# State-space layer: another order of VectorE's work for the group mean, the second skip and the gate

**Trace summary.** The page is one execution under the profiler, slowest core; times in us unless marked ns, Lnnn a source line. Parts: engine busy times, 40 slices in busy tenths (PEclk is TensorE's granted clock), DMA queues, the critical chain, the costliest instruction groups (busy, mean ns, idle before and its releaser), DMA issues.

```text
span 2610.8 us, 36297 instructions
## 1 busy us (share of the span) xinstructions
PE 2537.3 (97%) x15056; PEld 2169.7 (83%) x15056; DVE 1165.8 (45%) x1672; ACT 980.8 (38%) x1500; POOL 1023.5 (39%) x759
## 2 busy tenths in 40 slices
PE   7999999999999999899999899999999999999999
PEld 5777777777777787899999899999996667788887
DVE  5454453065445423789899533211235554412211
ACT  4333333343333333444444433222335554423321
POOL 4445444434444443233333245444433010544443
PEclk9999999999999999999999999999999999999999
DMA  4233333323333332222222133233222000333332
GB/s 141 92 95 105 91 94 100 93 75 98 102 91 96 105 96 67 63 66 64 67 62 61 58 89 100 87 91 96 88 71 70 17 25 17 91 103 97 89 97 89
DMA packets 61268, 215.55 MB, mean 83 GB/s; under 512 B 8176, under 2 KB 8560, under 8 KB 61104
## 3 DMA queue, kind: packets, MB, share of 16 engines
q1 hardware_dynamic: 57248, 202.05, 26.1%
q10 hardware_dynamic: 3856, 11.18, 1.3%
HBM read 211.10 MB, written 2.10 MB: 82 GB/s over the span
## 4 chain that ended last, share of the span: by engine, by line
PE 85%; DVE 10%; issue 3%; ACT 2%; DMA 0%; POOL 0%; DVEq 0%; ACTq 0%
PE psum L397 74%; PE psum L491 1%; PE psum L501 1%; PE psum L1040 1%; DVE sb_mix_lo L2205 1%; DVE sb_xs L2076 1%; PE psum L1008 1%; PE psum L643 1%; PE psum L409 1%; PE psum L1006 1%; DVE sb_lift L2048 1%; DVE sb_ct L2076 1%; PE psum L985 0%; DVE sb_top L2502 0%; DVE sb_rinv L1695 0%
## 5 line engine op out<-in xcount | busy, mean ns | idle before, releaser
L370 POOL TENSOR_TENSOR sb_w_lo<-sb_w_raw,sb_w_hi 128x512 fp32r<-128x512 f32 x754 | 1022.3, 1379 | 1564.5 <-ACT sb_w_hi L1168 1564.2
L397 PE MATMUL psum<-sb_h_hi,sb_w_hi 128*128 128x512 f32 (+1 forms) x2648 | 813.6, 349 | 34.1 <-DVE sb_h_lo L1704 20.5
L397 PE MATMUL psum<-sb_h_lo,sb_w_hi 128*128 128x512 f32 (+1 forms) x2648 | 791.9, 340 | 0.0
L397 PE MATMUL psum<-sb_h_hi,sb_w_lo 128*128 128x512 f32 (+1 forms) x2648 | 788.9, 339 | 0.0
L1168 ACT ACTIVATE sb_w_hi<-sb_w_raw 128x1024 fp32r<-128x1024 f32 x377 | 395.6, 1054 | 622.1 <-PE psum L397 454.0
L397 PEld LDWEIGHTS psum<-sb_h_hi,sb_w_hi 128*128 128x128 f32 x2648 | 456.3, 189 | 106.5 <-issue 25.7
L397 PEld LDWEIGHTS psum<-sb_h_lo,sb_w_hi 128*128 128x128 f32 x2648 | 455.3, 189 | 60.0 <-issue 4.1
L397 PEld LDWEIGHTS psum<-sb_h_hi,sb_w_lo 128*128 128x128 f32 x2648 | 455.3, 189 | 56.2
L397 PE MATMUL psum<-sb_mix_hi,sb_w_hi 128*128 128x264 f32 (+1 forms) x1424 | 415.4, 337 | 13.9 <-POOL sb_w_lo L370 5.8
L397 PE MATMUL psum<-sb_mix_lo,sb_w_hi 128*128 128x264 f32 (+1 forms) x1424 | 410.9, 334 | 0.0
L397 PE MATMUL psum<-sb_mix_hi,sb_w_lo 128*128 128x264 f32 (+1 forms) x1424 | 409.6, 333 | 0.0
(11 more groups left out here) (290 smaller groups left out, 2334.7 us busy)
## 6 DMA issues: line engine op xcount, KB each, us to landing
sb_w_raw<-in_weights SPq DMA_DIRECT2D x377, 512.0 KB, 3.6
sb_decay<-in_decay ACTq DMA_DIRECT2D x16, 640.0 KB, 3.9
sb_resid<-in_x SPq DMA_DIRECT2D x4, 512.0 KB, 9.2
out<-sb_resid SPq DMA_DIRECT2D x8, 256.0 KB, 2.1
sb_s<-in_positions ACTq DMA_DIRECT2D x1, 256.0 KB, 8.1
sb_cols<-in_cols ACTq DMA_DIRECT2D x1, 158.5 KB, 4.3
sb_table<-in_rope_table ACTq DMA_DIRECT2D x1, 132.0 KB, 3.1
sb_ones<-in_ones ACTq DMA_DIRECT2D x1, 64.0 KB, 5.4
```

What stands on the lines that cost most here:

```text
L370: low = e.tensor_tensor(g.w_lo[:, u % 4, at], g.w_raw[:, u % 2, at], g.w_hi[:, u % 4, at].bitcast(F32), ALU.subtract)
L397: mm = e.matmul(g.psum[0:m, at + b, 0:wd], w[:, slot, P * i:P * i + m], xs[:, tile, c:c + wd], start=first and n == 0, stop=last and n == 2)
```

**Timings so far.**

| | us |
|---|---|
| median of 3 runs | 2613.96 |
| lowest, highest | 2611.17, 2616.41 |
| the profiled execution, its span | 2612.58, 2610.8 |
| TensorE busy | 2537.3 (97%) |
| VectorE busy | 1165.8 (45%) |
| ScalarE busy | 980.8 (38%) |
| GpSimd busy | 1023.5 (39%) |
| 1284 to 1342 us of the span (within the groups): TensorE, VectorE busy | 57.04, 51.89 of 58 |

**Reference program.**

```python
zxbcdt = h @ w_in
z, xbc, dt = jnp.split(zxbcdt, [...], axis=-1)
xbc = jax.nn.silu(causal_depthwise_conv_2(xbc, conv_w, conv_b))
xs, b_in, c_in = jnp.split(xbc, [...], axis=-1)
...
cb = jnp.einsum('bclgn,bcsgn->bcgls', c_c, b_c)
y_diag = jnp.einsum('bcgjls,bcsgjp->bclgjp', cb[:, :, :, None] * decay, xdt)
states = jnp.einsum('bclgn,bclgjp->bcgjpn', b_c, xdt * decay_to_end[..., None])
... # scan of the states over the chunks gives prev
y_off = jnp.einsum('bclgn,bcgjpn->bclgjp', c_c, prev) * decay_from_start[..., None]
y = (y_diag + y_off).reshape(bsz, n_chunks * SSD_CHUNK, SSD_D_INNER)[:, pad:]
y = y + xs.astype(f32) * jnp.repeat(d_skip.astype(f32), SSD_HEAD_DIM)
g = (y * jax.nn.silu(z.astype(f32))).reshape(bsz, L, SSD_GROUPS, SSD_D_INNER // SSD_GROUPS)
g = g * lax.rsqrt(jnp.mean(g * g, axis=-1, keepdims=True) + EPS)
g = g.reshape(bsz, L, SSD_D_INNER) * norm_g.astype(f32)
return g.astype(h.dtype) @ w_out
```

**Change tried.** Three instructions or pairs change their place on VectorE; nothing is added or left out. The group mean goes between the multiply with the decay and the skip that follows it; the second skip of a group goes ahead of the fourth lift; the gate goes ahead of both gated outputs.

```diff
@@ dve_ssd_state_y
     e.wait_ge(S["c_state"], n)
     e.wait_ge(S["decay1"], n)
     e.tensor_tensor(cdec, cdec, g.flat(4 * 512 + 248 + Q, L - Q), ALU.mult).then_inc(S["state_y"], 1)
+    if grp and c == 0:
+        dve_ssd_mean(g, e, grp - 1, 2)
     e.wait_ge(S["state_y"], n)
     e.wait_ge(S["silu"], 4 * grp + 3 + c)
     if grp >= 2:
@@ dve_ssd_setup
     if grp:
+        dve_ssd_gate(g, e, grp, 0)
         dve_ssd_gated(g, e, grp - 1, 0)
-    if grp:
-        dve_ssd_gate(g, e, grp, 0)
         dve_ssd_gated(g, e, grp - 1, 1)
     dve_ssd_cb(g, e, grp)
     if grp:
@@ dve_ssd
             if h == 0:
                 dve_ssd_state_y(g, e, grp, 0)
-                if grp:
-                    dve_ssd_mean(g, e, grp - 1, 2)
             if grp and h == 1:
                 dve_ssd_normed(g, e, grp - 1)
             if h == 1:
                 dve_ssd_skip(g, e, grp, 0)
+            if h == 3:
+                dve_ssd_skip(g, e, grp, 1)
             if not last:
                 dve_ssd_lift(g, e, grp + 1, h)
@@
                 dve_ssd_conv(g, e, grp + 1, h, range(2 if h == 1 else 0, 4))
-        dve_ssd_skip(g, e, grp, 1)
         if not last:
             dve_ssd_setup(g, e, grp + 1)
```

**Predicted.** TensorE, issuing almost without a break, was taken to bound the stage. Gate 1.8 us plus mean 2.3 to 2.7 us gave 4.1 to 4.5 us; less 0.7 us, 2614.0 became 2610.3 us, range 2606.5 to 2614.5 us.

**Effect.** The edit hardly moved the run time (+0.21%).

The changed kernel takes 2617.71 us (median of 20 runs, 2613.22 to 2623.61), the kernel before 2612.96 us (20 runs, 2610.05 to 2616.41). The ratio is 1.0021 with a 95% interval of 1.0014 to 1.0028: slower, by 4.75 us in the medians. The profiled execution (2622.88 us) is of the second. Two executions that lie far above all others (one of 5041.35 us of the kernel before, one of 2777.06 us of a kernel of the experiments) are left out of every comparison.

The account below looks back on a forecast made before the run.

Parts of the forecast that it names:

- The first gap: Start of the next group's second unit: moving the mean closes TensorE's 0.38 us idle, 2.3 to 2.7 us in all.
- The second gap: Sixth unit, waiting for the gate multiply: the gate ahead of a gated output closes 0.32 us idle, 1.8 us in all.
- what the skip gives back: Skip ahead of the last lift delays convolution and ScalarE's squares; sum costs up to 0.2 us per group, 0.7 us off.
- The strongest way to the other side: Delayed convolution holds ScalarE's queue, squares and products over 0.7 us per group beyond savings: about 2619 us; slower given 0.07.

**Why the prediction was wrong.**

The main cause: the second skip, moved ahead of the last lift, makes the sum of squares start later and take longer (1.80 instead of 1.00 us), and the products that TensorE needs stand behind that sum. TensorE waits for them 5.8 us in six groups, which eats the 4.1 us (0.68 us a group) that the mean and the gate bring and lengthens a group from 49.37 to 49.72 us. With the skip alone put back a group took 48.69 us and the kernel 2610.3 us, 0.09% less than before; with the skip alone moved a group took 49.79 us and the kernel 2618.3 us. The groups are 2.1 us of the 4.75 us between the medians; a good part of the rest comes of falls of TensorE's clock in a later layer, whose cause is open (last point).

- **The first gap, right.** The forecast let the mean, put ahead of the skip onto the decayed state, close TensorE's 0.38 us ahead of the second unit. It did: of nine such waits (4.4 us) two are left (1.8 us). It brought more than the idle time in the brackets: the unit began 0.65 us behind the start of the matmul ahead of it (1253.72 against 1253.07 us), and 0.02 us behind it after (1253.59 against 1253.57 us), because matmuls that do not wait overlap (those ahead of it last 0.28 us and start 0.11 us apart).
- **The second gap, right, but closed only by about half.** The gate ahead of the gated outputs was to close 0.32 us. The wait fell from 1.8 to 1.0 us over the groups, and 0.16 us are left in the group shown. Since TensorE came earlier by the first gap, it reached the sixth unit earlier too. Together the two moves were worth 0.68 us a group (49.37 to 48.69), near the 0.70 that the two gaps add up to. That the total agrees is luck: the first gave about 0.6 us and the second under 0.2.
- **The step that failed: what the skip gives back.** The forecast named the path (convolution, ScalarE's squares, sum, products) and priced it at up to 0.2 us a group, 0.7 us in all. It cost 1.03 us a group (49.72 less 48.69), 6.2 us in six. The term was mis-sized because it counted only that the squares come later, and left the sum behind them as long as it was. All times here are from the multiply with the decay at the group's start. With the mean and the gate moved and the skip in its old place, the sum began 34.92 us in and took 1.00 us, the products ended at 39.12 and TensorE began the state sums at 39.57, a slack of 0.45 us. With the skip moved too, the sum began at 35.48, 0.56 us later, and took 1.80 us, 0.80 us longer; the products ended at 40.48, 1.36 us later. That is 0.91 us more than the slack, and with the 0.14 us from the end of the products to TensorE's start the state sums began at 40.62, 1.05 us later than without the skip. Had the sum still taken 1.00 us, they would have begun 0.25 us later by the same steps (an estimate from these numbers; no run shows it), close to the 0.2 us of the forecast.
- **Why the sum took longer.** The sum reads two operands from SBUF, and in the groups two to seven it ran beside GpSimd's subtractions in every kernel but one. It ended 0.56 to 0.57 us behind the end of the subtraction that was running when it began: that had 0.44 us to go in the kernel before, 0.93 us with ScalarE's squares put ahead of a split, 1.24 us in the changed kernel, and the sum took 1.00, 1.50 and 1.80 us. Where it ran with no subtraction beside it, in the kernel that had it behind the products, it took 0.69 us. The Trainium skill ("SBUF — State Buffer", section "Who interferes with whom") says that a VectorE instruction with two SBUF inputs contends with a GpSimd instruction that reads SBUF; the trace agrees (0.69, 1.00 and 1.80 us), though no run here took GpSimd's work away.
- **The path is shown, not only named.** With ScalarE's two squares put ahead of a split of 1.04 us, and VectorE's order left as the change has it, the wait for the products vanished, a group took 48.68 us and the kernel 2608.8 us, 0.12% less than before. With the sum put behind the products, the wait vanished too, but the late sum held ScalarE 4.25 us and TensorE waited 8.5 us for a decay: 50.10 us a group.
- **The strongest way to the other side was the right one.** It was put as the delayed convolution holding ScalarE's queue, and with it squares and products, by more than 0.7 us a group beyond what is saved, at 2619 us. That is the path that set the time, with 0.35 us a group beyond what is saved. That the measured 2617.7 us lies near its 2619 is in part chance, since over half of the 4.75 us is not from the groups.
- **What the groups do not explain.** 2.1 us in six groups are less than half of the 4.75 us between the medians. The lower 12 of 20 runs have a median of 2615.5 us, about 2.5 us above before, and that fits the groups; the old order with a fill that brought a group to 49.70 us took 2615.2 us. The other 8 runs are about 7 us higher. In the profiled one, 6.4 us of that lie in the attention layer: behind four of six waits of 1.4 us, unchanged in length, TensorE's clock fell, and the stretch behind the first of them took 4.21 instead of 2.59 us, at a granted clock of 0.83 in the 10 us around it. Such runs came again when the changed kernel was run once more (3 of 11 above 2623 us), once in 11 runs of the old order made longer, and in none of 75 runs of the kernel before, nor of 44 runs of the four kernels with other orders. The mean clock varies in the kernel before too, by less: 3 of 35 runs lay from 2616.2 to 2617.4 us at 0.993. That the falls depend on where the attention layer lies in time is a theory that agrees with this but is not shown. The length of a group alone does not seem to bring them: the skip moved alone (49.79 us a group) and the sum behind the products (50.10 us) had no such run in 11 each. Why just this change brings them is open.

**What to carry to other kernels.**

When an engine that sets the end is made to arrive earlier, look for what it meets next. An operand whose chain comes earlier too keeps its slack (the products, 0.50 us before and 0.45 us with the mean and the gate moved); one whose chain does not, or which another part of the change delays, becomes the next wait. An instruction moved within one in-order engine delays all that stands between its old and its new place, and the price may be paid by way of another engine's queue: here VectorE's convolution, ScalarE's squares, VectorE's sum, TensorE's wait. An instruction that starts later can also fall beside other work and take longer, so its old duration is no safe term: here 0.80 of the 1.36 us came of that. Two parts of a change that look harmless by themselves are worth a run each; here one part was worth 0.68 us a group and the other cost about 1 us.

**What was not expected of the hardware.**

- TensorE's clock fell to its lower level behind waits of only 1.4 us in the attention layer, in some executions and not in others of the same code: the stretch behind the wait took 2.59 us at 2.4 GHz and 4.21 us with the fall. Four such falls came in one execution and none in another of the same kernel (217.01 and 210.70 us for the layer). A program's runs can so lie in two clusters about 7 us apart, with some between, and how many lie in the upper one differed between kernels that are the same in that layer: 11 of 31 runs of the changed kernel, none of 75 of the kernel before.
- The same sum of two SBUF tiles (128 x 528 f32) on VectorE took 0.69, 1.00, 1.50 and 1.80 us in four kernels. Beside GpSimd's subtractions it ended 0.56 to 0.57 us behind the one that was running when it started; 0.69 us is its time with none beside it.
